# A gated recurrence whose value-free work is issued during the value projection, and a final gather finished row by row

## What was changed

During projection chunks 21 to 27 the three engines also do the work that needs no values: the convolution, its product and its square, the exponentials of the decays, the scaled keys and queries, and (after chunk 26) the twelve transposes of the keys. After the values are stored, one accumulator bank per head is used: squares, sums, logarithms and exponentials go head by head, with the logarithms and the exponentials of the four heads grouped. The order of the output projection's chunks is turned so that the convolution's four come first, and the barrier is replaced by waits for the parts that a chunk reads. At the end, the last four chunks of `peer_v` are multiplied row tile by row tile instead of chunk by chunk, the last row tile in two halves of 512 columns, and SyncE stores the output. One load of a decay table shares a semaphore with two others.

```diff
+        KDT = flat(BB).rearrange("p (c n) -> p c n", c=4)
...
-            looped("wout2", 8, lambda m: dr["w_out2"].rearrange("(k p) n -> k p n", p=P)[m])
+            for m in range(NK):
+                k = (m + 4) % NK
+                load((FIRST["wout2"] + m, 0, 0), dr["w_out2"][k * P:(k + 1) * P, :])
...
+            for t in range(NT):
+                sp.wait_ge(sem("out_ready"), t + 1 if t < NT - 1 else NT + 1)
+                w = D if t < NT - 1 else 512
+                sp.dma_start(dr["out"][t * P:(t + 1) * P, 0:w], X[:, t, 0:w]).then_inc(sem("out_landed"), 16)
+            sp.dma_start(dr["out"][t * P:(t + 1) * P, 512:D], XN[:, t, 512:D]).then_inc(sem("out_landed"), 16)
+            sp.wait_ge(sem("out_landed"), 16 * (NT + 1))
...
-            for t in range(NT):
-                pool.wait_ge(sem("out_ready"), t + 1)
-                pool.dma_start(dr["out"][t * P:(t + 1) * P, :], X[:, t, :]).then_inc(sem("out_landed"), 16)
-            pool.wait_ge(sem("out_landed"), 16 * NT)
...
             for m in range(24, 28):
                 split_high(act, (c0 + m + LEAD, 0, 0))
+                if m == 24:
+                    act.wait_ge(sem("lv_scores"), 4 * len(LEVELS))
+                    nc.scalar.activation(SC8, BB, ACT.Exp).then_inc(sem("bb_exp"), 1)
+                    nc.scalar.activation(eb, flat(BB)[:, 127::128], ACT.Exp).then_inc(sem("bb_exp"), 1)
+                if m == 25:
+                    act.wait_ge(sem("dk_diff"), 1)
+                    nc.scalar.activation(SC9, SC9, ACT.Exp).then_inc(sem("dk_exp"), 1)
+                if m == 26:
+                    nc.scalar.preload_act_table(ACT.Ln)
+                    act.wait_ge(sem("cv_done"), 1)
+                    nc.scalar.activation(CC, CB, ACT.Square).then_inc(sem("hg_squares"), 1)
+            for c in range(3):
+                act.wait_ge(sem("kd_turned"), c + 1)
+                nc.scalar.activation(KDT[:, c, :], PS[:, 4 + c, :], ACT.Copy).then_inc(sem("kd_stored"), 1)
             act.wait_ge(sem("chunk_used"), c0 + 28)
             act.wait_ge(sem("lv_ready"), len(LEVELS))
             for t in range(NT):
-                last = nc.scalar.activation(HV[:, t, :], PS[:, t, :], ACT.Copy)
-            last.then_inc(sem("v_stored"), 1)
-            act.wait_ge(sem("cv_done"), 1)
-            nc.scalar.activation(CC, CB, ACT.Square).then_inc(sem("cv_sq"), 1)
-
-            nc.scalar.activation(CX, BB, ACT.Exp)
-            nc.scalar.activation(eb, flat(BB)[:, 127::128], ACT.Exp)
-            act.wait_ge(sem("dk_diff"), 1)
-            nc.scalar.activation(SC9, SC9, ACT.Exp).then_inc(sem("dk_exp"), 1)
-            act.wait_ge(sem("kd_turned"), 1)
+                nc.scalar.activation(HV[:, t, :], PS[:, t, :], ACT.Copy).then_inc(sem("v_stored"), 1)
+            for n in range(4):
+                act.wait_ge(sem("hg_sums"), n + 1)
+                nc.scalar.activation(CC[:, n, :], PS[:, 4 + n, :], ACT.Ln, bias=con("eps")).then_inc(sem("hg_logs"), 1)
+            for n in range(2):
+                act.wait_ge(sem("hg_logs"), 2 * n + 2)
+                nc.scalar.activation(CC[:, 2 * n:2 * n + 2, :], CC[:, 2 * n:2 * n + 2, :], ACT.Exp, scale=-0.5)                    .then_inc(sem("hg_rstd"), 1)
+
+            def square_of(h):
+                act.wait_ge(sem("o_done"), h + 1)
+                nc.scalar.activation(SC9[:, h, :], PS[:, 4 + h, :], ACT.Square).then_inc(sem("hg_squares"), 1)
+
+            def log_of(h):
+                act.wait_ge(sem("hg_sums"), 4 + h + 1)
+                nc.scalar.activation(SC9[:, h, :], PS[:, h, :], ACT.Ln, bias=con("eps")).then_inc(sem("hg_logs"), 1)
+
+            def conv_high(n):
+                act.wait_ge(sem("cv_normed"), 2 * n + 2)
+                nc.scalar.activation(HHr[:, 4 + 2 * n:6 + 2 * n, :], CB[:, 2 * n:2 * n + 2, :], ACT.Copy)\
+                    .then_inc(sem("y2_high"), 1)
+
+            def head_high(h):
+                act.wait_ge(sem("y2_ready"), h + 1)
+                nc.scalar.activation(HHr[:, h, :], SC8[:, h, :], ACT.Copy).then_inc(sem("y2_high"), 1)
+
+            square_of(0)
+            square_of(1)
+            conv_high(0)
+            square_of(2)
+            log_of(0)
+            conv_high(1)
+            square_of(3)
+            for h in range(1, 4):
+                log_of(h)
             for h in range(4):
-                last = nc.scalar.activation(SC8[:, h, 0:384], PS[:, 4 + h, 0:384], ACT.Copy)
-            last.then_inc(sem("kd_stored"), 1)
-
-            act.wait_ge(sem("cv_sums"), 1)
-            link(nc.scalar.activation(CC, PS[:, 0:4, :], ACT.Ln, bias=con("eps")))
-            nc.scalar.activation(CC, CC, ACT.Exp, scale=-0.5).then_inc(sem("cv_rstd"), 1)
-            act.wait_ge(sem("o_done"), 1)
-            nc.scalar.activation(SC9, PS[:, 0:4, :], ACT.Square).then_inc(sem("o_sq"), 1)
-            for hh in range(2):
-                rs = SC9[:, 2 * hh:2 * hh + 2, :]
-                act.wait_ge(sem("o_sums"), 2 * hh + 2)
-                link(nc.scalar.activation(rs, PS[:, 4 + 2 * hh:6 + 2 * hh, :], ACT.Ln, bias=con("eps")))
-                nc.scalar.activation(rs, rs, ACT.Exp, scale=-0.5).then_inc(sem("o_rstd"), 1)
-            act.wait_ge(sem("cv_normed"), 1)
-            nc.scalar.activation(HHr[:, 4:8, :], CB, ACT.Copy).then_inc(sem("y2_high"), 1)
-            for n in range(2):
-                hs = slice(2 * n, 2 * n + 2)
-                act.wait_ge(sem("y2_ready"), n + 1)
-                nc.scalar.activation(HHr[:, hs, :], SC8[:, hs, :], ACT.Copy).then_inc(sem("y2_high"), 1)
-            barrier(act, "states")
+                act.wait_ge(sem("hg_logs"), 4 + h + 1)
+                nc.scalar.activation(SC9[:, h, :], SC9[:, h, :], ACT.Exp, scale=-0.5).then_inc(sem("hg_rstd"), 1)
+            for h in range(4):
+                head_high(h)
...
             for t in range(NT):
-                act.wait_ge(sem("rows_added"), 3 * NT + t + 1)
-                nc.scalar.activation(JUNK, X[:, t, :], ACT.Square, accum_out=sumsq[:, t:t + 1]).then_inc(sem("end_squares"), 1)
+                if t < NT - 1:
+                    act.wait_ge(sem("rows_added"), 3 * NT + t + 1)
+                    nc.scalar.activation(JUNK, X[:, t, :], ACT.Square, accum_out=sumsq[:, t:t + 1])\
+                        .then_inc(sem("end_squares"), 1)
+                else:
+                    for h in range(2):
+                        hs = slice(512 * h, 512 * h + 512)
+                        act.wait_ge(sem("rows_added"), 3 * NT + t + h + 1)
+                        nc.scalar.activation(JUNK[:, hs], X[:, t, hs], ACT.Square, accum_out=product_sq[:, h:h + 1])\
+                            .then_inc(sem("end_squares"), 1)
                 act.wait_ge(sem("end_mean"), t + 1)
                 nc.scalar.activation(rstd[:, t:t + 1], rstd[:, t:t + 1], ACT.Sqrt).then_inc(sem("end_root"), 1)
+            t = NT - 1
+            act.wait_ge(sem("last_factors"), 2)
+            nc.scalar.activation(XN[:, t, 512:D], XN[:, t, 512:D], ACT.Copy, scale=rstd[:, t:t + 1]).then_inc(sem("out_ready"), 1)
...
                     take(n - 1)
-                if m == 22:
+                if m == 21:
                     dve.wait_ge(sem("p2_stored"), 20)
                     link(nc.vector.tensor_tensor(CC, CC, CX, ALU.mult))
-                if 24 <= m:
-                    convolve(m - 24)
-            nc.vector.tensor_tensor(CB, CB, CX, ALU.mult).then_inc(sem("cv_done"), 1)
-
-            b = flat(BB).rearrange("p (b x) -> p b x", x=P)
-            nc.vector.tensor_tensor(flat(SC9).rearrange("p (b x) -> p b x", x=P), b[:, :, P - 1:P].to_broadcast([P, 16, P]), b,
-                                    ALU.subtract).then_inc(sem("dk_diff"), 1)
-            dve.wait_ge(sem("dk_exp"), 1)
-            nc.vector.tensor_tensor(SC9, SC9, HK, ALU.mult).then_inc(sem("kd_ready"), 1)
-            nc.vector.tensor_tensor(CX, CX, HQ, ALU.mult).then_inc(sem("qx_ready"), 1)
+                if m == 22:
+                    convolve(0)
+                    convolve(1)
+                if m == 23:
+                    convolve(2)
+                if m == 24:
+                    convolve(3)
+                    b = flat(BB).rearrange("p (b x) -> p b x", x=P)
+                    nc.vector.tensor_tensor(flat(SC9).rearrange("p (b x) -> p b x", x=P),
+                                            b[:, :, P - 1:P].to_broadcast([P, 16, P]), b, ALU.subtract).then_inc(sem("dk_diff"), 1)
+                if m == 25:
+                    nc.vector.tensor_tensor(CB, CB, CX, ALU.mult).then_inc(sem("cv_done"), 1)
+                if m == 26:
+                    dve.wait_ge(sem("dk_exp"), 1)
+                    nc.vector.tensor_tensor(SC9, SC9, HK, ALU.mult).then_inc(sem("kd_ready"), 1)
+                if m == 27:
+                    dve.wait_ge(sem("bb_exp"), 2)
+                    nc.vector.tensor_tensor(SC8, SC8, HQ, ALU.mult).then_inc(sem("qx_ready"), 1)
 
             for c in range(3):
```

(202 more changed lines are left out.)

## The computation

```python
def second_block(x, c, ...):
    ...
        h = rmsnorm(x, norm1_w[l]) * (1.0 + scale1) + shift1
        proj = h @ w_in[l]
        y_a = hgrn2_group(proj[..., :4 * HGRN_WIDTH], lower_bounds[l], hgrn_onorm_w[l])
        y_b = short_conv_group(proj[..., 4 * HGRN_WIDTH:], conv_w[l], conv_onorm_w[l])
        mix = jnp.concatenate([y_a, y_b], axis=-1) @ w_out[l]
        x = x + gate1 * mix

        h = rmsnorm(x, norm2_w[l]) * (1.0 + scale2) + shift2
        x = x + gate2 * peer(h, peer_w_query[l], peer_sub_keys[l], peer_u[l], peer_v[l])
    return rmsnorm(x, final_norm_w)

def hgrn2_group(p, lb, onorm_w):        # 4 heads of 128
    q, f_raw, i, g = jnp.split(pf, 4, axis=-1)
    f = lb + (1.0 - lb) * jax.nn.sigmoid(f_raw)
    k = (1.0 - lb) * jax.nn.sigmoid(-f_raw)
    o = hgrn2_chunkwise(heads(q), heads(k), heads(i), heads(jnp.log(f)))   # i are the values
    o = group_rmsnorm(o, onorm_w, HGRN_HEADS) * jax.nn.silu(g)
    ...
    # per chunk, b = cumsum(log f):
    #   o     = scores @ v + (q * exp(b)) @ state
    #   state = exp(b_last) * state + (k * exp(b_last - b)).T @ v

def short_conv_group(p, conv_w, onorm_w):
    b_gate, c_gate, xin = jnp.split(p, 3, axis=-1)
    y = b_gate * causal_conv3(c_gate * xin, conv_w)
    return group_rmsnorm(y, onorm_w, CONV_GROUPS)

def peer(...):
    ...   # chosen experts; dense here: 128 chunks of 128 experts
    return jnp.einsum('thk,thkd->td', (gate * act).astype(xb.dtype), v)
```

## The kernel as it stood

| | |
|---|---|
| median of three runs | 2809.83 us |
| the profiled execution's own time | 2808.66 us |
| its span in the profile | 2806.8 us |
| PE busy | 2708.3 us (96%) |
| DVE, ACT, POOL busy | 1512.1, 1078.3, 202.7 us |
| chain that ended last | PE 93%, DVE 3%, ACT 2%, issue 1% |
| mean granted clock of TensorE | 0.98 |

### One profiled run, no edit

How to read it: one execution, slowest core, us unless ns; L and a number is a source line. 1 busy time by engine, 2 the same in 40 slices (tenths; PEclk the granted TensorE clock), 3 DMA queues, 4 the chain that set the end, 5 groups by cost and what they waited for, 6 DMA issues and landing times.

```text
span 2806.8 us, 33380 instructions
## 1 busy us (share of the span) xinstructions
PE 2708.3 (96%) x13009; PEld 2246.4 (80%) x13009; DVE 1512.1 (54%) x2480; ACT 1078.3 (38%) x1468; POOL 202.7 (7%) x127
## 2 busy tenths in 40 slices
PE   7989998999999996999999999999999999999997
PEld 6867777888887884788888888888888888888886
DVE  4364654655535664477677565656324444444444
ACT  4344453433325435433333345555433333333332
POOL 0010000000000000000011233333000000000000
PEclk9988999999999997999999999999999999999998
DMA  5223343223332220333444454545565655566552
GB/s 194 85 67 98 113 128 90 87 93 97 100 96 82 83 75 23 113 103 104 152 141 146 126 180 164 215 167 212 194 235 193 206 194 187 184 202 199 187 187 83
DMA packets 148508, 392.11 MB, mean 140 GB/s; under 512 B 10944, under 2 KB 44752, under 8 KB 146832
## 3 DMA queue, kind: packets, MB, share of 16 engines
q1 hardware_dynamic: 94176, 274.86, 30.9%
q10 hardware_dynamic: 51904, 102.77, 10.4%
q0 software_dynamic: 2288, 12.54, 1.2%
HBM read 318.82 MB, written 71.30 MB: 139 GB/s over the span
## 4 chain that ended last, share of the span: by engine, by line
PE 93%; DVE 3%; ACT 2%; issue 1%; DMA 0%; DVEq 0%; POOL 0%; SPq 0%; ACTq 0%; POOLq 0%
PE PS L263 27%; PE PS L264 27%; PE PS L265 27%; PE PS L1940 4%; PE PS L1719 1%; PE PS L1856 1%; PE PS L1803 1%; PE PS L1790 1%; PE PS L407 1%; DVE WL L258 1%; PE PS L1918 1%; DMA RAW<-in_w_in 0%; PE PS L413 0%; PE PS L1722 0%; ACT A L443 0%
## 5 line engine op out<-in xcount | busy, mean ns | idle before, releaser
L258 DVE TENSOR_TENSOR WL<-RAW,WH 128x1024 fp32r<-128x1024 f32 x462 | 593.8, 1287 | 801.2 <-ACT WH L252 754.7
L263 PE MATMUL PS<-HH,WH 128*128 128x512 f32 x1696 | 668.1, 394 | 9.8 <-DVE HL L424 8.2
L252 ACT ACTIVATE WH<-RAW 128x1024 fp32r<-128x1024 f32 x462 | 486.1, 1053 | 460.1 <-PE PS L265 440.4
L264 PE MATMUL PS<-HL,WH 128*128 128x512 f32 x1696 | 660.3, 389 | 0.0
L265 PE MATMUL PS<-HH,WL 128*128 128x512 f32 x1696 | 660.2, 389 | 0.0
L263 PE MATMUL PS<-WH,WGH 128*128 128x512 f32 x1024 | 398.5, 389 | 0.7 <-ACT ROW L1007 0.7
L264 PE MATMUL PS<-WL,WGH 128*128 128x512 f32 x1024 | 398.3, 389 | 0.0
L265 PE MATMUL PS<-WH,WGL 128*128 128x512 f32 x1024 | 398.3, 389 | 0.0
L263 PEld LDWEIGHTS PS<-HH,WH 128*128 128x128 f32 x1696 | 318.6, 188 | 79.9 <-DVE HL L424 11.1
L265 PEld LDWEIGHTS PS<-HH,WL 128*128 128x128 f32 x1696 | 318.3, 188 | 66.6
L264 PEld LDWEIGHTS PS<-HL,WH 128*128 128x128 f32 x1696 | 318.7, 188 | 62.6
(11 more groups left out here) (319 smaller groups left out, 2950.9 us busy)
## 6 DMA issues: line engine op xcount, KB each, us to landing
RAW<-in_peer_u SPq DMA_DIRECT2D x128, 512.0 KB, 3.7
RAW<-in_peer_v SPq DMA_DIRECT2D x128, 512.0 KB, 4.3
gate_matrices<-A ACTq DMA_DIRECT2D x8, 4096.0 KB, 13.1
A<-gate_matrices ACTq DMA_DIRECT2D x32, 1024.0 KB, 7.3
A<-acts ACTq DMA_DIRECT2D x32, 1024.0 KB, 10.6
RAW<-in_w_ada SPq DMA_DIRECT2D x48, 512.0 KB, 3.8
RAW<-in_ffn_up SPq DMA_DIRECT2D x44, 512.0 KB, 3.6
acts<-GATE SPq DMA_DIRECT2D x64, 256.0 KB, 2.8
```

The lines of the kernel that those rows point to most:

```text
L252: nc.scalar.activation(WHr[:, slot(c), 0:w], RAW[:, slot(c), 0:w], ACT.Copy).then_inc(sem("high_done"), 1)
L258: nc.vector.tensor_tensor(WLr[:, slot(c), 0:w], RAW[:, slot(c), 0:w], WH[:, slot(c), 0:w], ALU.subtract).then_inc(sem("low_done"), 1)
L263: nc.tensor.matmul(out, L[0], R[0], start=first, stop=False)
L264: nc.tensor.matmul(out, L[0], R[1], start=False, stop=False)
```

## Forecast, written ahead of the run

TensorE was taken to set the time nearly everywhere except the recurrence and the end; 2809.8 less 28.5 and 8.5 us gave about 2773 us, range 2764 to 2786, with chance 0.94 of over 0.5% faster.

## Timing with the edit

The kernel now needs 1.0% less time.

The changed kernel takes 2784.22 us (median of four runs, 2776.69 to 2784.35) against 2809.7 us for the kernel before it: a ratio of 0.9895, with a 95% interval of 0.9873 to 0.9916. That is about 25 us faster, inside the forecast range and 11 us above the forecast time.

A forecast was written before the change was run, and what follows sets the result against it.

The forecast's parts named there:

- The recurrence saves 28.5 us: Between last value chunk and first output product: shortening the chain of ScalarE and VectorE passes saves about 28 us, summed as 28.5.
- The estimate of what stays, 21.5 us: Recurrence after the change: 9 us to the first head, two table loads (2.6 us), a dozen quarter passes with handoffs (10 us).
- Taking the value-free work off the chain: Recurrence: three or four ScalarE passes, three VectorE passes and the key transposes leave the chain; no separate size given.
- Letting TensorE start with the convolution's chunks: Output projection: TensorE can start on these chunks once the last head is normalised; no separate size given.
- Four table loads are dropped: Recurrence: the change drops four ScalarE table loads from the chain, 1.28 us each.
- The passes moved under the chunks fit into VectorE's idle time: Last value chunks: moved passes should fit VectorE's idle time, so only some 1.5 us of transposes lengthen the chunks.
- The end saves 8.5 us: 10.8 less tail, some 2 us of stall: Kernel's end: row-wise finishing saves 10.8 us of an 18 us tail, against a 2 us stall for weights; net 8.5 us.
- The sum, 2773 us: Whole kernel: 2809.8 less 28.5 for the recurrence and 8.5 for the end, about 2773 us.
- The clock could stay at a half through the output projection, 38 us: Strongest way to lose: 192 matmuls at 0.43 instead of 0.23 us, 38 us more, time near 2811 us; no own chance.

## Review

### Why the prediction held, and where its 11 us went

The change made the kernel about 25 us faster (2784.22 against 2809.7 us), because the stretch from the last value product to the first output product shrank by 28.1 us (23.5 instead of 51.6 us) and the work after the last product by 10.9 us (7.2 instead of 18.1 us). Of the 28.1 us, 18.6 are waits of TensorE that are gone, and 9.5 are shorter busy time: the mean granted clock there rose from 0.73 to 0.90, and 1.5 us of transposes were moved ahead. 10.8 us of the gain were lost again in the attention stage, where the change has only a shared semaphore, which by itself left the time as it was: there TensorE ran at 1.2 GHz in all of the 40 us from 240 to 280 us, where the traced run of the kernel before had a mean granted clock of 0.70.

Point by point:

- *The recurrence saves 28.5 us.* The stretch shrank by 28.1 us, and the transposes moved ahead of the last value chunk lengthened the chunks by 1.4 us: 26.7 us net. With this part alone the kernel took 2784.25 to 2784.96 us in three of four runs. The estimate of what stays, 21.5 us, was 2 us short: the first head's output was ready for its square 10.4 us after the last value product, not 9.
- *Taking the value-free work off the chain is worth most of it.* With that work put back behind the values the stretch was 41.4 us instead of 23.5, 17.9 of the 28.1 us, and the median 2801.29 us instead of 2784.22. That is more than the passes themselves: after 11.4 us of waiting TensorE ran the transposes and means at a granted clock of 0.50, 4.4 us slower. Letting TensorE start with the convolution's chunks is worth 5.3 us of the stretch: with one more wait, for all parts of the convolution and the heads, it was 28.8 us. If the pieces add up, the remaining 5 us (51.6 - 41.4 - 5.3) fall to single heads and fewer table loads; this is not shown, as those were not tried apart.
- *Four table loads are dropped.* Seven stood between the values and the output projection before, three now, 1.28 us each. Only two of the four are gone from the kernel, which has 33 loads instead of 35; the other two now stand under the last value chunks, at 1050.47 and 1065.50 us. In this kernel ScalarE loads a table at each change from logarithm to exponential. The Trainium skill, "ScalarE: Activation LUTs", section "Table sets: the hidden batching unit", lists a set that holds both; by that, the last four exponentials would need no load of their own. The trace does not agree for the sets that this build loads: a load stands before the logarithms and another before the exponentials.
- *The passes moved under the chunks fit into VectorE's idle time.* They did: in the trace TensorE has no wait for VectorE under the last value chunks.
- *The end saves 8.5 us: 10.8 less tail, some 2 us of stall.* The tail shrank by 10.9 us and the two stalls are 2.2 us together; 8.7 us net. Before, VectorE worked for 12.9 us after the last product of TensorE and the last store landed 5.2 us later; now it is 4.1 and 3.1 us, where the forecast had 4 and 3.5. With this part alone eight of ten runs were 2800.95 to 2803.4 us. How much of it is SyncE's store and how much the order of rows was not tried apart.
- *The sum, 2773 us.* This step failed: it took the rest of the kernel to be the same as in the one trace read. The kernel before already has levels: 22 of 31 runs lie between 2807.83 and 2813.4 us and nine between 2818.89 and 2821.05. The changed kernel has 2773.33 and 2776.69 us, and six runs at 2784.2 to 2785.4. Lowest against lowest the gain is 34.5 us, highest against highest 35.7 us, close to the forecast 37; the medians compare one kernel's lower level with the other's upper one. In the traces of the other kernels the difference of levels is the attention stage's clock; for the changed kernel itself it is inferred, as both its traces are of the upper level. The range, up to 2786 us, held with 2 us to spare for a loss that the forecast had no term for, which is luck.
- *The clock could stay at a half through the output projection, 38 us.* It did not: some twelve matmuls of the output projection took 0.43 us each and the next ones 0.23 us, so about 5 us of it ran at half clock. The clock did take back part of the gain, but 800 us earlier, in a stage that the forecast had not looked at.

What sets the course of the clock there is not settled. In the bad course the mean granted clock from 240 to 280 us is 0.50, in the mild one 0.70; one trace, of the kernel with the end's part alone, lies between with 0.64 and lost 2.8 us. The shared semaphore alone leaves the time as it was (ratio 1.0001, 0.9986 to 1.0015); the bad course appeared with it alone, with the recurrence's part alone, and the mild one with the whole change plus one wait. So none of the parts is needed for it and none forbids it. Whether the change makes it more frequent (six of eight runs; four of five, by their times, with the value-free work put back; against nine of 31 before) stays open. The Trainium skill, "TensorE: Matmul & The Clock Gate", section "What's actually happening", says that the gate watches activity in a way that is not aligned to the kernel's start, so that its steps fall differently from run to run. By that rule the same program would have several times, as it has here. The traces agree so far as they go: at 224 us the kernels before and after are 0.33 us apart, and from there their clocks part. How late a kernel gets there does not decide it: with the shared semaphore alone it was 0.74 us behind the kernel before and took the bad course, with the whole change plus one wait 0.77 us and took the mild one.

### What to carry to other kernels

Before you add up a gain, look at several runs of the kernel before: if they lie on levels some 10 us apart, find the stage that makes them, and compare kernels level with level or stage by stage. Work that does not need the last operand belongs under that operand's chunks; beside its own time that saved slow products here, which TensorE ran at half clock after a wait of 11.4 us (4.4 of 17.9 us). A last stage that ends all at once can be finished tile by tile, if the stall for operands that are then wanted earlier is counted (here 2.2 us for 10.9 us).

### What the hardware showed that was not expected

In the bad course TensorE was busy in all of 240 to 280 us and yet stayed at 1.2 GHz, with 132 matmuls started; in the mild one it had 2.7 us of idle time in the same stretch and a mean clock of 0.70. Busy time alone says little here, as the same products last longer at half clock: sixteen of 64x32 took 3.62 us at 0.50 and 1.97 us at full clock. The Trainium skill, "TensorE: Matmul & The Clock Gate", section "What's actually happening", has activity release the throttle; this stretch does not agree with that if the busy time of the trace, whose ends are modelled, is taken for activity.

The 512 KB stores of the output that SyncE issued took 2.6 us from issue to landing, those that GpSimd issued 2.9 us; SyncE's two of 256 KB took 2.0 and 2.3 us. The order of the work around them differs too, so the issuing engine is not shown to be the cause. These are the rows of the issues by line (out<-in, engine, operation, count, KB each, median us), first after, then before:

```profile
out<-X SPq DMA_DIRECT2D x3, 512.0 KB, 2.6
out<-X SPq DMA_DIRECT2D x1, 256.0 KB, 2.0
out<-A SPq DMA_DIRECT2D x1, 256.0 KB, 2.3
```

```profile
out<-X POOLq DMA_DIRECT2D x4, 512.0 KB, 2.9
```
